# A transformer layer's opening reordered: constants loaded beside the work, shift and scale 1 turned by small products, first feature half modulated on its own

## The edit

The block that loaded the constants and waited for them is gone: ScalarE's queue issues them inside `front`, each with a semaphore of its own. The order of the big loads becomes x 0 to 3, w_ada tiles 2 and 0 (first feature half of scale 1 and shift 1), the first pair of w_in, w_ada 3 and 1, x 4 to 11, all on SyncE's queue. The partial sums of shift and scale 1 are copied whole (128 partitions) and summed over the row groups and turned into columns by products with a 0/1 matrix of two columns; their bias comes as columns. Features 0 to 3 are modulated when the first two tiles are summed, features 4 to 7 after the other two. The first pair of w_in is multiplied feature by feature, both tiles side by side, with the rest of the transposes and of the partial sums in between. `early` takes six slots instead of four. Shift and scale 1 are no longer stored to memory.

```diff
-def load_constants(nc, dram, consts):
-
-    with ExitStack() as ctx:
-        s = Scope(nc, ctx)
-        loaded = s.sem("constants_loaded")
-        block = ctx.enter_context(nc.Block())
-
-        @block.sync
-        def _(sp):
-            sp.dma_start(consts["cols"][:], dram["cols"][:, :]).then_inc(loaded, 16)
-            sp.dma_start(consts["ident"][:], dram["ident"][:, :]).then_inc(loaded, 16)
-            sp.dma_start(consts["ones"][:], dram["ones"][:, :]).then_inc(loaded, 16)
-            sp.wait_ge(loaded, 48)
...
+    FIRST_MOD = (2, 0, 3, 1)
+    ADA_SLOT = (0, 1, 2, 5)
+    HD_ = DF // 2
...
-            return early[:, t] if t < NEED else late[t % 2]
+            return early[:, ADA_SLOT[t]] if t < NEED else late[t % 2]
+
+        def mod_part(t):
+
+            return row[:, t // 2, 512 * (t % 2):512 * (t % 2) + 512]
...
+        def ps_col(t):
+
+            return ps_c[:, 64 + 8 * t:72 + 8 * t].rearrange("p (f q) -> p q f", q=2)
...
+        def normed_before(n, f):
+
+            return {(0, 4): (4, 5), (0, 6): (6,), (1, 0): (7,), (1, 4): (8, 9), (1, 6): (10, 11)}.get((n, f), ())
...
+            def load_ada(t):
+                sp.dma_start(mod_tile(t), dram["w_ada"][FIRST_MOD[t]]).then_inc(ada_in[t], 16)
+
+            def load_x(t):
+                sp.dma_start(x[:, t], dram["x"][P * t:P * t + P, :]).then_inc(x_in[t], 16)
+
             sp.dma_start(c_rows[:], dram["c"][:, :]).then_inc(o["c_in"], 16)
-            sp.dma_start(early[:, 0], dram["w_ada"][0]).then_inc(ada_in[0], 16)
-            for t in range(NEED):
-                load_bias(t)
-            for t in range(1, NEED):
-                sp.dma_start(early[:, t], dram["w_ada"][t]).then_inc(ada_in[t], 16)
+            for t in range(NT + 1):
+                load_x(t)
+            load_ada(0)
+            load_ada(1)
             for b in range(2):
                 sp.dma_start(w[:, b], dram["w_in"][b]).then_inc(w_loaded[b], 16)
+            load_ada(2)
+            load_ada(3)
+            for t in range(NT + 1, TT):
+                load_x(t)
...
-            for t in range(TT):
-                if t >= TT // NT:
-                    pool.wait_ge(ada_in[t // 4 + (t % 4) // 2], 16)
-                pool.dma_start(x[:, t], dram["x"][P * t:P * t + P, :]).then_inc(x_in[t], 16)
...
+            def columns(t):
+                if t == 0:
+                    pe.wait_ge(o["pick_in"], 16)
+                pe.wait_ge(o["parts_kept"], t + 1)
                 for f in range(4):
                     at = 64 + 2 * (4 * t + f)
-                    mm = nc.tensor.transpose(ps_c[:, at:at + 2], mod_row(t)[:, P * f:P * f + P], consts["ident"][0:2, 0:2])
-                mm.then_inc(o["rows_turned"], 1)
+                    mm = nc.tensor.matmul(ps_c[:, at:at + 2], mod_part(t)[:, P * f:P * f + P], pick[:], start=True, stop=True)
+                mm.then_inc(o["columns_full"], 1)
+
+            def warm(n):
+                for _ in range(n):
+                    nc.tensor.matmul(ps[:, 0, 1], consts["ident"][:], x[:, 0, 0:NB], start=True, stop=True)
+
+            def product_pair(n, k):
+                for b in range(2):
+                    if (n, k) == (0, 0):
+                        pe.wait_ge(w_split[b], 1)
+                    if b == 0:
+                        pe.wait_ge(o["h_lo"], DF * n + k + 1)
+                    at = slice(NB * n, NB * n + NB)
+                    mm = split_product(nc, ps[:, b, n], (w_hi[b][:, k], w_lo[b][:, k]), (h_hi[:, k, at], h_lo[:, k, at]),
+                                       start=(k == 0), stop=(k == DF - 1))
+                    if k == DF - 1:
+                        mm.then_inc(full[b][n], 1)
...
             pe.wait_ge(o["silu"], 1)
-            partial(0)
-            partial(1)
-            turn_rows(0)
-            partial(2)
-            turn_rows(1)
-            partial(3)
             turn_x(0, 0)
             turn_x(0, 1)
-            turn_rows(2)
-            turn_rows(3)
-            for f in range(2, DF):
-                turn_x(0, f)
-            product(0, 0, 0)
-            product(0, 1, 0, turning=1)
-            product(0, 0, 1, turning=2)
-            product(0, 1, 1)
-            pe.wait_ge(o["h_act"], DF // 2 * NT)
-            product(0, 0, 2)
-            pe.wait_ge(o["h_dve"], DF // 2 * NT)
-            product(0, 1, 2)
+            partial(0)
+            columns(0)
+            partial(1)
+            columns(1)
+            warm(2)
+            for n in range(NT):
+                if n == NT - 1:
+                    pe.wait_ge(o["h_act"], DF // 2 * NT)
+                    pe.wait_ge(o["h_dve"], DF // 2 * NT)
+                for k in range(DF):
+                    if (n, k) == (0, 1):
+                        partial(2)
+                    if (n, k) == (0, 2):
+                        columns(2)
+                    if (n, k) == (0, 4):
+                        partial(3)
+                        columns(3)
+                    if n == 0:
+                        turn_x((k + 2) // DF, (k + 2) % DF)
+                    elif n == 1 and k < DF - 1:
+                        for j in (10 + 2 * k, 11 + 2 * k):
+                            turn_x(j // DF, j % DF)
+                    product_pair(n, k)
             partial(NEED)
...
+                if (n, f) in ((0, 0), (0, HD_)):
+                    act.wait_ge(o["shift_kept"], f // HD_ + 1)
+                    act.wait_ge(o["scale1"], f // HD_ + 1)
...
+            act.dma_start(consts["ident"][:], dram["ident"][:, :]).then_inc(o["ident_in"], 16)
+            act.dma_start(consts["cols"][:], dram["cols"][:, :]).then_inc(o["cols_in"], 16)
+            act.dma_start(pick[:], dram["mod_pick"][:, :]).then_inc(o["pick_in"], 16)
+            act.dma_start(consts["ones"][:], dram["ones"][:, :]).then_inc(o["ones_in"], 16)
...
+            def keep_part(t):
+                dve.wait_ge(o["parts_full"], t + 1)
+                V.tensor_copy(mod_part(t), ps_mod(t)).then_inc(o["parts_kept"], 1)
+
+            def add_columns(t):
+
+                part, at = FIRST_MOD[t] // 2, slice(HD_ * (FIRST_MOD[t] % 2), HD_ * (FIRST_MOD[t] % 2) + HD_)
+                dve.wait_ge(o["columns_full"], t + 1)
+                bias = col(consts, "b_mod1", DF * part + at.start, HD_).unsqueeze(1).to_broadcast([P, 2, HD_])
+                if part == SHIFT1:
+                    V.tensor_tensor(mod[:, part, :, at], ps_col(t), bias, ALU.add).then_inc(o["shift_kept"], 1)
+                    dve.wait_ge(o["shift_kept"], t // 2 + 1)
+                else:
+                    step(V.scalar_tensor_tensor(out=mod[:, part, :, at], in0=ps_col(t), scalar=1.0, in1=bias, op0=ALU.add, op1=ALU.add))
+                    norm1 = col(consts, "norm1", at.start, HD_).unsqueeze(1).to_broadcast([P, 2, HD_])
+                    V.tensor_tensor(consts["scale1"][:, :, at], mod[:, part, :, at], norm1, ALU.mult).then_inc(o["scale1"], 1)
+                    dve.wait_ge(o["scale1"], t // 2 + 1)
...
-            for t in range(NEED):
-                normalise(2 * t)
-                normalise(2 * t + 1)
-                add_rows(t)
-            dve.wait_ge(o["rows_turned"], NEED)
-            V.tensor_copy(mod[:, 0:2].rearrange("p j q f -> p j f q"), ps_c[:, 64:64 + 8 * NEED].rearrange("p (j f q) -> p j f q", j=2, q=2)).then_inc(o["mod"], 1)
-            dve.wait_ge(o["mod"], 1)
-            for q in range(2):
-                ins = V.tensor_tensor(consts["scale1"][:, q], mod[:, SCALE1, q], col(consts, "norm1"), ALU.mult)
-            ins.then_inc(o["scale1"], 1)
-            dve.wait_ge(o["scale1"], 1)
+            for t in range(4):
+                normalise(t)
+            for t in range(2):
+                keep_part(t)
+                add_columns(t)
             for n in range(NT):
                 for f in range(0, DF, 2):
+                    if (n, f) == (0, 4):
+                        keep_part(3)
+                    for t in normed_before(n, f):
+                        normalise(t)
+                    if (n, f) == (0, 4):
+                        add_columns(3)
                     modulate(n, f + 1)
                     low(n, f)
                     low(n, f + 1)
-                if n == 0:
-                    for t in range(8, TT):
-                        normalise(t)
-            dve.wait_ge(consts["mod_stored"], 16 * NEED)
+                    if (n, f) == (0, 0):
+                        keep_part(2)
+                    if (n, f) == (0, 2):
+                        add_columns(2)
             nc.vector.memset(row[:], 0.0).then_inc(ready, 1)
```

More of the change, by code:

```diff
@@ L31 @@
                   ("w0", 8), ("a0", 8), ("k_k", 4), ("k_a", 4), ("r_k", 4), ("gn_w", 4), ("gn_b", 4),
-                  ("qa_norm", 6), ("kva_norm", 2), ("q_gain", 1), ("k_gain", 1)):
+                  ("qa_norm", 6), ("kva_norm", 2), ("q_gain", 1), ("k_gain", 1), ("b_mod1", 16)):
     COLS[_name] = (_n, _w)
@@ L164, in front @@
         wa_in = s.sb("prep_w_a", [P, 2, 2, P])
```

(95 more changed lines are left out.)

## The program it belongs to

```python
mod = (jax.nn.silu(c) @ w_ada + b_ada)[:, None, :]
shift1, scale1, gate1, shift2, scale2, gate2 = jnp.split(mod, 6, axis=-1)
h = rms_norm(x, norm1) * (1 + scale1) + shift1
p = h @ w_in
p_rwkv, p_mla, p_gate = jnp.split(p, [RWKV_COLS, RWKV_COLS + MLA_COLS], axis=-1)
...
```

## The kernel as it stood

| | |
|---|---|
| time, median of 3 | 2588.1 us (2587.7 to 2592.88) |
| profiled execution, span | 2595.5 us |
| TensorE busy in the span | 2379.0 us (92%) |
| first product with w_in starts | 58.74 us |
| group after the first pair starts | 99.00 us |

### Its profile

The page is one execution under the profiler, slowest core; times in us unless marked ns, Lnnn a source line. Parts: engine busy times, 40 slices in busy tenths (PEclk is TensorE's granted clock), DMA queues, the critical chain, the costliest instruction groups (busy, mean ns, idle before and its releaser), DMA issues. The chain is left out here.

```text
span 2595.5 us, 53626 instructions
## 1 busy us (share of the span) xinstructions
PE 2379.0 (92%) x22387; PEld 1896.0 (73%) x22387; DVE 1674.4 (65%) x2471; ACT 1105.1 (43%) x1933; POOL 793.6 (31%) x511
## 2 busy tenths in 40 slices
PE   4999999999997999999889799998999996999997
PEld 2778777788886888888878666666877884566664
DVE  4744468976563565656477566666886876666664
ACT  3310033344431565656455455553123221666664
POOL 2222245454442444544123200002200000545553
PEclk7999999999998998999999999999999997999998
DMA  7234434444434233322143611104756445999994
GB/s 302 100 134 138 139 109 150 146 143 143 147 123 168 60 101 88 89 77 77 49 144 101 164 34 32 30 12 158 240 159 225 167 146 222 340 347 327 329 309 102
DMA packets 196193, 394.07 MB, mean 152 GB/s; under 512 B 39856, under 2 KB 105168, under 8 KB 182896
## 3 DMA queue, kind: packets, MB, share of 16 engines
q1 hardware_dynamic: 173776, 322.58, 37.1%
q0 software_dynamic: 12960, 36.59, 5.1%
q10 hardware_dynamic: 9216, 31.46, 3.0%
HBM read 294.57 MB, written 106.48 MB: 155 GB/s over the span
## 5 line engine op out<-in xcount | busy, mean ns | idle before, releaser
L99 PE MATMUL ps_in<-h_t_low,w_in_high 128*128 128x512 f32 x960 | 381.3, 397 | 0.0
L100 PE MATMUL ps_in<-h_t_high,w_in_low 128*128 128x512 f32 x960 | 374.2, 390 | 0.0
L101 PE MATMUL ps_in<-h_t_high,w_in_high 128*128 128x512 f32 x960 | 373.9, 390 | 0.0
L99 PEld LDWEIGHTS ps_in<-h_t_low,w_in_high 128*128 128x128 f32 x960 | 180.4, 188 | 47.6 <-issue 9.3
L1269 POOL TENSOR_TENSOR wkv_levels<-wkv_nt,level_mask 128x1024 f32<-128x1024 f32 x60 | 140.7, 2364 | 231.9 <-ACT wkv_nt L1214 231.9
L101 PEld LDWEIGHTS ps_in<-h_t_high,w_in_high 128*128 128x128 f32 x960 | 180.2, 188 | 38.3
L100 PEld LDWEIGHTS ps_in<-h_t_high,w_in_low 128*128 128x128 f32 x960 | 180.4, 188 | 34.8
L508 ACT COPY p_row<-ps_in 128x512 f32<-128x512 f32 x72 | 42.1, 589 | 288.3 <-PE ps_in L101 244.5
L330 POOL CAST w_in_high<-w_in_tile 128x1024 fp32r<-128x1024 f32 x40 | 47.9, 1198 | 340.4 <-PE ps_in L101 339.1
L3106 PE MATMUL ps_xy<-w_tile,hidden_turned 128*128 128x512 f32 x272 | 125.1, 603 | 12.1 <-DMA w_tile<-in_w 10.8
L2243 POOL TENSOR_TENSOR fin_y<-fin_y 128x1024 f32<-128x1024 f32 x6 | 15.6, 2600 | 363.6 <-DMA fin_y<-wkv_y 363.6
(11 more groups left out here) (432 smaller groups left out, 6288.9 us busy)
## 6 DMA issues: line engine op xcount, KB each, us to landing
merged_t<-in_w SPq DMA_DIRECT2D x36, 1024.0 KB, 11.4
w_tile<-in_w SPq DMA_DIRECT2D x34, 1024.0 KB, 14.6
w_now<-in_w SPq DMA_DIRECT2D x30, 1024.0 KB, 13.9
wkv_in<-front_area SPq DMA_DIRECT2D x24, 1024.0 KB, 5.0
w_in_tile<-in_w_in SPq DMA_DIRECT2D x40, 512.0 KB, 3.6
front_area<-in_w_ada SPq DMA_DIRECT2D x8, 2048.0 KB, 9.5
p_t<-p_mixed ACTq DMA_DIRECT2D x24, 512.0 KB, 3.3
gates<-p_mixed ACTq DMA_DIRECT2D x16, 768.0 KB, 4.0
```

The lines of the kernel that those rows point to most:

```text
L99: nc.tensor.matmul(out, w[0], x[1], start=start, stop=False)
L100: nc.tensor.matmul(out, w[1], x[0], start=False, stop=False)
L101: return nc.tensor.matmul(out, w[0], x[0], start=False, stop=stop)
```

## Timing with the edit

Run time went up by 0.51%.

| | before | after |
|---|---|---|
| median, us | 2590.49 (2587.62 to 2598.94) | 2607.47 (2601.97 to 2614.18) |
| ratio | | 1.0051, 95% interval 1.003 to 1.0072 |
| profiled execution, span | 2595.5 us | 2600.2 us |

The kernel after is 8 to 19 us slower by the interval. The two profiled executions lie closer together than the medians: 2601.97 us is the lowest time of the kernel after, and the execution profiled before lay above its median.

A forecast was written before the change was run, and what follows sets the result against it. Up to the first w_in pair a serial opening was taken to bound the kernel, not TensorE. Ending that pair at 84 to 85 us instead of 99, less 2 for a split, nets 12 to 13: 2575 us, range 2566 to 2582.

The forecast's parts named there:

- TensorE is full behind the first pair of w_in: After 99.00 us TensorE was taken as full, so time saved in the opening should reach the kernel's end.
- The first product: Opening: first big product at 28 to 31 us instead of 58.74, after w_in's arrival and two splits.
- The order of loads and the sum over 7.3 MB at full DMA: Opening loads: x 2.1, w_ada 4.2, w_in 1.0 MB at 433 GB/s, 17 us; w_in there at 20 to 24.
- The last link: Before the first product: two w_in splits, about 4.2 us each with casts, follow the arrival of w_in.
- The end of the first pair: End of the opening's first w_in pair: at 84 to 85 us instead of 99.
- the first block of 512 tokens: Opening: eight pairs, two more weight tiles and one stall of about 4 us, lasting to about 53 us.
- the second: Second block, paced by VectorE: about 20 us.
- its own terms: Second block: 2.2 us per two features on VectorE, plus five normalisations of at least 0.81 us each.
- The third block: Third block of the first w_in pair: 11 us of products.
- The split of the next w_in tile: After the first pair: both tiles end together, so the next split no longer hides and gives back about 2 us.
- 12 to 13: Net gain forecast from the opening, in us, after the next split's give-back.
- The counter-case, products at half clock: Opening: stalls halve the early products' clock; opening ends about 106 us, whole 2597 us. Chance of slower 0.03.

The follow-up runs named there:

- 256 records on: Kernel after plus 218 counting instructions (160 behind the turn of c, the rest behind the first stage's last product): 2604.97 us, ratio 1.0053 against the kernel before.
- 38 and 256: Kernel after plus 256 counting instructions (160 and 96 in two places of TensorE's stream): 2611.7 us, ratio 1.009 against the kernel before, 2590.07.

## Review

### Why the prediction was wrong

It was wrong in direction: about 13 us faster was forecast, 2575 us, and the kernel came out 13 us slower by the ratio of 1.0051 (17 us by the medians, 2607.47 against 2590.49).

The step that failed was the sentence that TensorE is full behind the first pair of w_in, so that time saved before it should reach the end. TensorE is full in most of the input projection (97 to 100% busy in each 100 us from 100 to 700), and the saving got as far as that stage's end: the scan began at 802.68 us instead of 806.79. It was lost in the stage behind, the RWKV scan, whose code is the same: in the profiled executions it took 498.3 us instead of 484.1. The forecast had no term for what a longer instruction stream does to a later stage.

The main cause of the slowdown is that the change lengthened TensorE's instruction stream ahead of the scan by 38 records. In the kernel before, 38 instructions without any use, put into an idle wait of the opening, raised the time from 2590.07 to 2600.81 us (ratio 1.0040, 1.0019 to 1.0061), though the opening ended no later (98.87 us, before 99.00). The same 38 put behind the scan left it at 2591.61 against 2590.19 (1.0001). In the kernel after, with ten fillers cut so that the scan stands in its old place, the time was 2591.83 us against 2594.68 before (0.9995, 0.9978 to 1.0013); with the same cut and 38 more useless instructions it was 2605.95 (1.0049, 1.0032 to 1.0066).

How the place costs time is shown in part. TensorE's stream arrives in transfers of 16.4 KB, 255 records by the page's count, and at some of these borders it stands, for 0.7 to 3.6 us, until 1.2 to 1.6 us after such a transfer has ended. Summed over the scan, its waits for nothing shown were 14.7 to 18.7 us in the four kernels whose scan stood at its old place in the stream (or 256 records on) and 19.8 to 23.7 in the four whose scan stood 38 records further (or 38 and 256). By the means, 17.1 and 21.9, that is some 5 us of the 10.7 to 14.1.

The other part that the record shows is the granted clock. Behind the longest wait it fell to its lower level (0.50 from 995 to 1000 us). In the two profiled executions the scan spent 47.5 us at that level before and 61.6 after. If half of such time is lost, that is 7 us more, an estimate from these two figures, and with 6.9 us more of waits it makes up the scan's 14.2. Averaged over each kernel's executions, the granted clock of the whole kernel was 0.9674 to 0.9699 in the kernels with the scan in the old place and 0.9650 to 0.9668 in those with the moved one (0.9699 and 0.9650 in the two kernels that are 14.1 us apart, but only 0.9681 and 0.9665 in the two that are 10.7 apart). The clock goes with the place, then, but it also changes from execution to execution: in the profiled ones the scan spent 31.7 to 51.2 us at the lower level in the old place and 36.3 to 61.6 in the moved one. A scan freed of these borders was not tried, so how the loss divides between waits and clock stays open.

The Trainium skill, "Runtime: NRT & Kernel Launch", section "Instruction fetch mechanics", says that the instruction memory is refilled in blocks of 16 KiB, 256 instructions. The 16.4 KB transfers and the waits at multiples of 256 records agree. The same section of the Trainium skill says that the cost of crossing such a border is mostly hidden. That holds here for 87 to 94 of the scan's 100 borders, which showed no wait over 0.7 us; at the others it was up to 3.64 us, and there the measurement decides.

Point by point on the rest:

- The first product was put at 28 to 31 us and came at 28.41. The order of loads and the sum over 7.3 MB at full DMA held: the first pair of w_in had landed at 20.78 and 22.05, with 20 to 24 forecast. The last link was another than forecast, though, so the time itself is partly luck: the split of the first tile had ended at 24.3 us, and TensorE waited its last 1.90 us for VectorE's low part of h.
- The end of the first pair was put at 84 to 85 us and came at 92.05. The mis-sized terms are the first block of 512 tokens, which ended about 57 instead of 53, and the second, about 24 us instead of 20. TensorE waited 2.62 us before 53.40 and 2.53 before 68.98 for VectorE's normalisations of x, and 1.57 before 63.36 for ScalarE. In TensorE's order the transposes of the next block stand ahead of products that were ready, and they need all four x tiles of that block normalised. The forecast had no normalisation in the first block, where the change puts three, and priced one at 0.81 us or more; with the root that VectorE fetches from ScalarE in between, they followed each other at 1.46 us (61.41 and 62.87). Its 20 us for the second block do not come from its own terms either: four times 2.2 and five times 0.81 make about 13. The third block took 11 us, as forecast.
- The split of the next w_in tile was to cost about 2 us; it cost 1.72.
- So the opening gave 5.2 us at the second pair's first product (95.69 instead of 100.85) and 4.1 at the end of the stage, not 12 to 13.
- The counter-case, products at half clock, did not come: the granted clock was 0.94 from 20 to 50 us and 0.97 from 50 to 100, with two stretches at half clock (45.1 to 48.5 and 69.0 to 72.4 us).
- With the place undone, and ten fillers less, the change is worth between 5.7 us of gain and 3.4 of loss (0.9978 to 1.0013 of 2594.68). The opening's 4 us lie inside that, and the times do not confirm them.

### What to carry to other kernels

Before a small gain or loss of a large unrolled program is put down to an edit, count how many instructions the edit puts ahead of later stages, and time the old kernel with as many idle instructions in the same place: here that alone was 0.4 to 0.5%, more than twice the 4.1 us that the opening had saved by the end of its stage. When a stage that no one touched changes its time, look for its waits "issue" and for the number of instructions between them. And where an engine seems free to start early, follow the order of the other engines that feed it: here TensorE's waits for VectorE's normalisations took back 5.2 us of the 14 to 15 that the opening was to gain.

### What the runs showed of the hardware that was not expected

- 38 instructions moved the time by 10.7 us in the kernel before and by 14.1 in the kernel after with ten fillers cut, though in both they ran inside a wait.
- Not every border of 256 records costs: of some 100 in the scan (25,700 records), six to thirteen showed a wait over 0.7 us, and many of them the same from kernel to kernel.
- An instruction that only counts up a semaphore took TensorE 0.152 us in a row of 160 (24.31 us), so a row of such instructions is not free beyond the wait that it is put into.
- One kernel's times spread by up to 23 us (2591.29 to 2614.26 in the kernel before with the 38 in its opening), more than the effect looked for, so that a pair of profiled executions could not settle where the time went.
